# The opening of a hybrid decoder block: norm of x by token tile with ScalarE's root, and the first weight chunks loaded in pieces

## What was changed

Each tile now has its own chain. VectorE sums tile 0's squares and ScalarE tile 1's. VectorE forms mean plus eps, ScalarE takes its square root (activation Sqrt), VectorE takes the reciprocal and corrects it in three steps, then scales x in halves of 512 columns. TensorE turns tile 0's blocks as its halves come, then tile 1's. The fillers of keep_busy go from 24 to 14 and from 5 to 3. The copy of the norm weights' columns moves from VectorE to ScalarE. Chunk 0 is loaded as 2, 2 and 4 channel blocks, chunks 1 and 2 as two halves, issued right behind x instead of behind the small rows; chunk 2 is also split in halves. The turning of the small rows moves from behind block 2 to behind block 7 of chunk 0. The table warmed on ScalarE is that of Sqrt instead of Exp.

```diff
+            def load_halves(n):
+                for k, landed in ((slice(0, KT // 2), raw_early[n - 1]), (slice(KT // 2, KT), raw_in[n])):
+                    sp.dma_start(raw[n][:, k, :], chunk_source(n)[0][1][:, k, :]).then_inc(landed, 16)
...
-            for k, landed in ((slice(0, KT // 2), raw_first), (slice(KT // 2, KT), raw_in[0])):
+            for k, landed in ((slice(0, 2), raw_first), (slice(2, KT // 2), raw_second), (slice(KT // 2, KT), raw_in[0])):
                 sp.dma_start(raw[0][:, k, :], chunk_source(0)[0][1][:, k, :]).then_inc(landed, 16)
-            sp.wait_ge(n1_in, 16)
-            sp.wait_ge(vec_in, 96)
-            load_chunk(1)
+            sp.wait_ge(x_tile[1], 16)
+            load_halves(1)
+            load_halves(2)
             sp.dma_start(upper[:], c_upper).then_inc(const_in, 16)
-            load_chunk(2)
+            load_chunk(3)
...
-            nc.scalar.activation(warm[:], ones[:, 0:1], ACT.Exp)
+            nc.scalar.activation(warm[:], ones[:, 0:1], ACT.Sqrt)
+            act.wait_ge(root_in, 1)
+            nc.scalar.activation(scol["x"][:, 4:5], scol["x"][:, 0:1], ACT.Sqrt).then_inc(roots, 1)
             act.wait_ge(x_tile[1], 16)
-            nc.scalar.activation(xn_sb[:, 1, 512:], x_sb[:, 1, 512:], ACT.Square, accum_out=scol["c"][:, 2:3]).then_inc(xss, 1)
-            act.wait_ge(rstd_ready, 1)
-            nc.scalar.activation(xn_sb[:, 1, 0:512], x_sb[:, 1, 0:512], ACT.Copy, scale=scol["x"][:, 5:6]).then_inc(xn_done, 1)
+            nc.scalar.activation(xn_sb[:, 1, :], x_sb[:, 1, :], ACT.Square, accum_out=scol["c"][:, 2:3]).then_inc(xss, 1)
+            act.wait_ge(root_in, 2)
+            nc.scalar.activation(scol["x"][:, 5:6], scol["x"][:, 1:2], ACT.Sqrt).then_inc(roots, 1)
+            act.wait_ge(pre_pe, 1)
+            nc.scalar.activation(cols_b[:, ROW_N1:ROW_N1 + KT], ps[7][:, P + ROW_N1:P + ROW_N1 + KT], ACT.Copy).then_inc(n1_cols, 1)
...
+            def mean_square(t):
+                nc.vector.tensor_scalar(scol["x"][:, t:t + 1], scol["c"][:, t + 1:t + 2], 1.0 / D_MODEL, EPS,
+                                        ALU.mult, ALU.add).then_inc(root_in, 1)
+
+            def one_over_root(t):
+                square, root, part = (scol["x"][:, c + t:c + t + 1] for c in (0, 4, 6))
+                y = scol["x"][:, 2 + t:3 + t]
+                dve.wait_ge(roots, t + 1)
+                link(nc.vector.reciprocal(y, root))
+                link(nc.vector.scalar_tensor_tensor(part, square, y, y, ALU.mult, ALU.mult))
+                link(nc.vector.scalar_tensor_tensor(part, part, -10.0 / 3.0, part, ALU.add, ALU.mult))
+                nc.vector.scalar_tensor_tensor(y, part, 5.0, y, ALU.add, ALU.mult).then_inc(rstd_ready, 1)
+
+            def scale_x(t, c):
+                dve.wait_ge(rstd_ready, t + 1)
+                nc.vector.tensor_scalar(xn_sb[:, t, 512 * c:512 * c + 512], x_sb[:, t, 512 * c:512 * c + 512],
+                                        scol["x"][:, 2 + t:3 + t], 3.0 / 8.0, ALU.mult, ALU.mult).then_inc(xn_done, 1)
+
+            mean_square(0)
+            one_over_root(0)
+            scale_x(0, 0)
             dve.wait_ge(xss, TT)
...
+            mean_square(1)
+            scale_x(0, 1)
+            one_over_root(1)
+            scale_x(1, 0)
+            scale_x(1, 1)
...
-            keep_busy(24)
+            keep_busy(14)
             pe.wait_ge(ident_in, 16)
             pe.wait_ge(n1_in, 16)
             transpose(ps[7][:, P + ROW_N1:P + ROW_N1 + KT], rows_b[ROW_N1:ROW_N1 + KT, :], KT).then_inc(pre_pe, 1)
-            keep_busy(5)
-            pe.wait_ge(xn_done, TT)
-            to_channels(xn_sb, range(KT // 2), tr_ready)
-            pe.wait_ge(xn_late, 1)
-            to_channels(xn_sb, range(KT // 2, KT), tr_ready)
+            keep_busy(3)
+            for t in range(TT):
+                for c in range(2):
+                    pe.wait_ge(xn_done, 2 * t + c + 1)
+                    to_channels(xn_sb, range(c * KT // 2, (c + 1) * KT // 2), tr_ready if t == TT - 1 else None, (t,))
...
-                            if k == 2:
+                            if k == KT - 1:
                                 row_columns()
...
-                    if n == 1 and half == 0:
+                    if n in (1, 2) and half == 0:
```

More of the change, by code:

```diff
@@ L342, in hybrid_block @@
         early_hi, early_lo, cols_set = sem("early_hi"), sem("early_lo"), sem("cols_set")
-        raw_first = sem("raw_first")
-        rstd_ready = sem("rstd_ready")
+        raw_first, raw_second = sem("raw_first"), sem("raw_second")
+        root_in, rstd_ready = sem("root_in"), sem("rstd_ready")
+        roots = sem("roots")
+        raw_early = [sem(f"raw_early{i}") for i in range(2)]
         rows_cum, sel_done, et_masked = sem("rows_cum"), sem("sel_done"), sem("et_masked")
@@ L356, in hybrid_block @@
         pre_pe, pre_dve, pre_act = sem("pre_pe"), sem("pre_dve"), sem("pre_act")
-        xss, xn_done, xn_late = sem("xss"), sem("xn_done"), sem("xn_late")
+        xss, xn_done, n1_cols = sem("xss"), sem("xn_done"), sem("n1_cols")
         tr_ready, h_hi_done, h_lo_done = sem("tr_ready"), sem("h_hi_done"), sem("h_lo_done")
@@ L516, in _ @@
             sp.dma_start(wsm[:, :, 2 * HEADS:], wi[:, :, NGATE:NGATE + 3 * HEADS]).then_inc(small_in, 16)
-            for n in range(3, len(CHUNKS)):
+            for n in range(4, len(CHUNKS)):
                 load_chunk(n)
@@ L626, in _, with split_hi_halves @@
             act.dma_start(rows_b[ROW_PE:NROWS, :], cmp_pe[0].rearrange("c j d -> (c j) d")).then_inc(vec_in, 16)
+            def split_hi_halves(n):
+                act.wait_ge(raw_early[n - 1], 16)
+                if n >= NSPL:
+                    act.wait_ge(half_done, 2 * SPLIT[n - NSPL] + 2)
+                nc.scalar.activation(w_hi[n % NSPL][:, 0:KT // 2, :], raw[n][:, 0:KT // 2, :], ACT.Copy).then_inc(early_hi, 1)
+                act.wait_ge(raw_in[n], 16)
+                nc.scalar.activation(w_hi[n % NSPL][:, KT // 2:, :], raw[n][:, KT // 2:, :], ACT.Copy).then_inc(hi_done, 1)
             def split_hi(n):
                 if n not in SPLIT_NO:
+                    return
+                if n == 2:
+                    split_hi_halves(n)
                     return
@@ L646, in _ @@
                 if k == 2:
+                    act.wait_ge(raw_second, 16)
                     nc.scalar.activation(w_hi[0][:, 2:KT // 2, :], raw[0][:, 2:KT // 2, :], ACT.Copy).then_inc(first_hi, 1)
@@ L652, in _ @@
                 if k == 0:
-                    act.wait_ge(pre_dve, 2)
+                    act.wait_ge(n1_cols, 1)
                 nc.scalar.activation(h_hi[:, k, :], ps[2 + k // 2][:, (k % 2) * SEQ:(k % 2 + 1) * SEQ], ACT.Copy,
@@ L910, in _ @@
                 if n == 0:
-                    act.wait_ge(raw_in[1], 16)
-                    for k, done in ((slice(0, KT // 2), early_hi), (slice(KT // 2, KT), hi_done)):
-                        nc.scalar.activation(w_hi[1][:, k, :], raw[1][:, k, :], ACT.Copy).then_inc(done, 1)
+                    split_hi_halves(1)
                 else:
@@ L993, in link, with split_lo_halves @@
                 dve.wait_ge(dve_step, count[0])
+            def split_lo_halves(n):
+                for k, split, parts, done in ((slice(0, KT // 2), early_hi, n, early_lo), (slice(KT // 2, KT), hi_done, n + 1, lo_done)):
+                    dve.wait_ge(split, parts)
+                    nc.vector.tensor_tensor(w_lo[n % NSPL][:, k, :], raw[n][:, k, :], w_hi[n % NSPL][:, k, :].bitcast(f32),
+                                            ALU.subtract).then_inc(done, 1)
             def split_lo(n):
                 if n not in SPLIT_NO:
+                    return
+                if n == 2:
+                    split_lo_halves(n)
                     return
@@ L1034, in _ @@
             dve.wait_ge(x_tile[0], 16)
[L1035 to L1038, removed]
+            nc.vector.tensor_tensor_reduce(xn_sb[:, 0, :], x_sb[:, 0, :], x_sb[:, 0, :], 1.0, 0.0, ALU.mult, ALU.add,
@@ L1039, in _ @@
                                            accum_out=scol["c"][:, 1:2]).then_inc(xss, 1)
-            dve.wait_ge(xss, TT)
[L1041 to L1049, removed]
+            dve.wait_ge(xss, 1)
+            def mean_square(t):
+                nc.vector.tensor_scalar(scol["x"][:, t:t + 1], scol["c"][:, t + 1:t + 2], 1.0 / D_MODEL, EPS,
+                                        ALU.mult, ALU.add).then_inc(root_in, 1)
@@ L1050, in _ @@
+            scale_x(1, 0)
+            scale_x(1, 1)
+            dve.wait_ge(n1_cols, 1)
             for q in range(2):
@@ L1055, in _ @@
             h_low(0, ROW_N1, range(KT // 2, KT))
+            split_lo_halves(1)
             dve.wait_ge(pre_pe, 3)
             link(nc.vector.tensor_copy(cols_b[:, ROW_N2:], ps[7][:, P + ROW_N2:P + NROWS]))
[L1058 to L1063, removed]
             nc.vector.tensor_copy(cols_a[:], ps[7][:, 0:CONV * 24]).then_inc(cols_set, 1)
@@ L1495, in transpose, with to_channels @@
```

(32 more changed lines are left out.)

## The computation

```python
def rmsnorm(x, w):
    y = x * lax.rsqrt(jnp.mean(x * x, axis=-1, keepdims=True) + NORM_EPS)
    return y * w

h = rmsnorm(x, norm1_w[l])
proj = h @ w_in[l]
(gq, gk, gv, gz, ga, gb, nq, nkv, ngate, mgate) = jnp.split(proj, offsets, axis=-1)
y_a = gated_deltanet(gq, gk, gv, gz, ga, gb, ...)
y_b = native_sparse_attention(nq, nkv, ngate, ...)
gate_a, gate_b = jnp.split(jax.nn.sigmoid(mgate), 2, axis=-1)
x = x + (gate_a * (y_a @ w_proj_a[l]) + gate_b * (y_b @ w_proj_b[l])) @ w_out[l]
h2 = rmsnorm(x, norm2_w[l])
x = x + (jax.nn.silu(h2 @ w_gate[l]) * (h2 @ w_up[l])) @ w_down[l]
```

## Where the time went without the edit

| what | us |
|---|---|
| median of three runs | 569.02 |
| profiled execution, own time | 568.66 |
| profiled execution, span | 566.2 |
| PE busy (TensorE matmul) | 560.4, 99% |
| DVE busy (VectorE) | 388.0, 69% |
| ACT busy (ScalarE) | 308.5, 54% |
| share of the chain that ended last on PE | 96% |
| one linked small step of rsqrt: busy, start to start | 0.16, 0.20 |
| granted TensorE clock, every stretch up to 60 us | 1.00 |

### One profiled run, no edit

One profiled execution on the slowest core, in us unless ns is written; L12 is line 12 of the kernel. 1 busy time (PEld: TensorE's weight loads), 2 busy tenths in 40 slices (PEclk: granted clock), 3 DMA queues, 4 the chain that ended last, 5 costly groups with the idle time before them and its releaser, 6 DMA issues.

```text
span 566.2 us, 9673 instructions
## 1 busy us (share of the span) xinstructions
PE 560.4 (99%) x3815; PEld 491.3 (87%) x3815; DVE 388.0 (69%) x620; ACT 308.5 (54%) x522; POOL 71.7 (13%) x84
## 2 busy tenths in 40 slices
PE   9999999999999999999999999999999999999997
PEld 9999999887998898788888888898888888888885
DVE  5879988858574734899774565667666656657564
ACT  4768568716545546574745443465545455454541
POOL 3122210973610000026000000000000000000000
PEclk9999999999999999999999999999999999999999
DMA  7944586186896451443343465654657676656622
GB/s 232 316 153 150 154 224 222 52 269 190 216 228 207 150 182 42 149 149 99 127 174 124 152 220 166 196 159 150 198 174 221 157 216 187 184 171 202 194 104 74
DMA packets 97350, 98.16 MB, mean 173 GB/s; under 512 B 4834, under 2 KB 79767, under 8 KB 97306
## 3 DMA queue, kind: packets, MB, share of 16 engines
q1 hardware_dynamic: 94992, 93.63, 53.2%
q0 software_dynamic: 1808, 2.78, 2.6%
q10 hardware_dynamic: 506, 1.14, 0.5%
HBM read 96.39 MB, written 1.84 MB: 173 GB/s over the span
## 4 chain that ended last, share of the span: by engine, by line
PE 96%; DVE 2%; ACT 1%; issue 0%; DVEq 0%; POOL 0%; ACTq 0%; POOLq 0%
PE ps L1490 19%; PE ps L1492 18%; PE ps L1491 18%; PE ps L1602 14%; PE ps L1605 7%; PE ps L1495 5%; PE ps L1723 4%; PE ps L1886 2%; PE ps L1860 2%; PE ps L1508 2%; PE ps L1577 1%; PE ps L1749 1%; PE ps L1758 1%; PE ps L1883 1%; DVE out_sb L1483 0%; DVE w_lo L1001 0%
## 5 line engine op out<-in xcount | busy, mean ns | idle before, releaser
L1001 DVE TENSOR_TENSOR w_lo<-raw,w_hi 128x2048 fp32r<-128x2048 f32 x75 | 173.8, 2317 | 94.6 <-ACT w_hi L634 94.6
L634 ACT ACTIVATE w_hi<-raw 128x2048 fp32r<-128x2048 f32 x75 | 143.5, 1913 | 77.7 <-PE ps L1492 70.6
L1602 PE MATMUL ps<-h_both,w_hi 128*128 128x512 f32 x352 | 122.6, 397 | 0.3 <-issue 0.2
L1605 PE MATMUL ps<-h_both,w_lo 128*128 128x256 f32 x352 | 91.2, 279 | 0.3 <-DVE h_both L1027 0.3
L1602 PEld LDWEIGHTS ps<-h_both,w_hi 128*128 128x128 f32 x352 | 63.8, 188 | 14.0 <-issue 1.8
L1490 PE MATMUL ps<-w_hi,h_both 128*128 128x512 f32 (+1 forms) x192 | 70.9, 369 | 0.3 <-DVE zs L1344 0.2
L1605 PEld LDWEIGHTS ps<-h_both,w_lo 128*128 128x128 f32 x352 | 66.3, 188 | 4.1 <-issue 0.6
L1492 PE MATMUL ps<-w_hi,h_both 128*128 128x512 f32 (+1 forms) x192 | 68.1, 354 | 0.0
L1491 PE MATMUL ps<-w_lo,h_both 128*128 128x512 f32 (+1 forms) x192 | 68.0, 354 | 0.0
L1490 PE MATMUL ps<-h_both,w_hi 128*128 128x256 f32 x208 | 59.5, 286 | 0.2 <-issue 0.2
L1491 PE MATMUL ps<-h_both,w_hi 128*128 128x256 f32 x208 | 58.8, 283 | 0.0
(11 more groups left out here) (381 smaller groups left out, 971.5 us busy)
## 6 DMA issues: line engine op xcount, KB each, us to landing
raw<-in_w_in SPq DMA_DIRECT2D x31, 1024.0 KB, 5.3
raw<-in_w_gate SPq DMA_DIRECT2D x22, 512.0 KB, 4.0
raw<-in_w_up SPq DMA_DIRECT2D x22, 512.0 KB, 5.2
raw<-in_w_down SPq DMA_DIRECT2D x11, 1024.0 KB, 4.9
raw<-in_cmp_w SPq DMA_DIRECT2D x8, 1024.0 KB, 5.8
raw<-in_w_proj_a SPq DMA_DIRECT2D x4, 1024.0 KB, 5.0
raw<-in_w_proj_b SPq DMA_DIRECT2D x4, 1024.0 KB, 5.1
raw<-in_w_out SPq DMA_DIRECT2D x4, 1024.0 KB, 5.1
```

What stands on the lines that cost most here:

```text
L634: nc.scalar.activation(w_hi[s % NSPL][:], raw[RAW_OF[n]][:], ACT.Copy).then_inc(hi_done, 1)
L1001: nc.vector.tensor_tensor(w_lo[s % NSPL][:], raw[RAW_OF[n]][:], w_hi[s % NSPL][:].bitcast(f32), ALU.subtract).then_inc(lo_done, 1)
L1602: cross = lambda stop: pe.matmul(banks[part][:], hi[:, k, part * P:(part + 1) * P], h_both[:, :, k, :], start=(k == 0), stop=stop)
L1605: end = pe.matmul(banks[part][:, 0:SEQ], lo[:, k, part * P:(part + 1) * P], h_hi[:, k, :], start=False, stop=False)
```

## Forecast, written ahead of the run

A serial opening up to about 18 us was taken as the bound, its gain reaching the end nearly whole. The split of h starting 1.3 us earlier gave the sum of -1.3 us: 567.7 us, range 566.9 to 569.0.

## Timing with the edit

About level: a run takes 0.46% less time than it did.

The kernel after the change takes 566.49 us (median of four runs, 566.33 to 566.68), beside 569.0 us for the kernel before. The ratio is 0.9954 with a 95% interval of 0.9939 to 0.9968: 1.8 to 3.5 us less. The profiled execution took 566.37 us over a span of 564.5 us.

A forecast was written before the change was run, and what follows sets the result against it.

The forecast's parts named there:

- The direction: Whole kernel: faster by over 0.2% was given 0.65, within 0.2% 0.24, slower 0.11.
- The gain of 1.3 us: Opening: the split of h starts 1.3 us earlier, the first chunk ends at about 16.9 us; sum -1.3 us.
- The norm's chain: Opening: tile 0's first half scaled at about 7.3 us, both of tile 1's scalings done at 9.75, against 10.11 before.
- Starting 2 us earlier gives only part back: First chunk: turns end 2.0 us earlier, but h's split only 1.3, with ScalarE and VectorE feeding at their old pace.
- What the loads do: Chunks 1 and 2: halved loads remove an idle wait of ScalarE that bound nothing; no gain counted.
- What bounded the opening before: Up to about 18 us: a serial chain of x landing, norm, turning, split of normed x, first chunk of matmuls.
- The way to slower that was named: Between the tiles: TensorE with fewer fillers idles, drops to its lower level, time about 571 us; slower given 0.11.

## Review

### Why the prediction was wrong

It forecast 567.7 us with a range of 566.9 to 569.0; the kernel takes 566.5. The direction was right, and so was the norm's part of the opening. The gain of 1.3 us was half of the measured 2.5.

**The main cause.** The first chunk of matmuls ends 1.48 us earlier (16.74 us instead of 18.22), because x is turned and split earlier, and nothing behind it gives that back: products at 79.17 us before stand at 77.72 after, and the profiled span is 1.7 us shorter. In seven of eight profiles, of six kernels, the span goes on for 547.6 to 548.3 us behind the end of the first chunk; in the eighth, with the stall told below, for 549.2.

Each of three parts is needed for the whole gain. With the 24 and 5 fillers of TensorE put back, x is scaled by 9.15 us all the same, but TensorE is not free until 9.95, the first chunk ends at 18.49 and the kernel takes 569.7 us. With the loads put back, the first chunk ends at 17.97, the second starts at 18.03 instead of 16.74, and the kernel takes 567.9. With the norm and the turning put back, TensorE has nothing to do for 1.85 us, and the kernel takes 568.6 with spans of 565.6 at best against 564.2. The new loads in the kernel before, with nothing else changed, give 569.7. The opening had several bounds of nearly the same length: TensorE's fillers, the norm, and the first weights.

**The norm's chain, worked out step by step: right, a little long.** It was put at 7.3 us for tile 0's first half and 9.75 for all of x. The trace has 7.08 and 9.18. ScalarE's sum over 1024 columns took 1.04 + 0.18 us against an estimate of 1.3 (twice 0.63 less a fixed part is itself under 1.26), and tile 1 happened to land 0.26 us earlier, at 5.57 instead of 5.83. The h split was expected at 9.65 and came at 9.31, the end of the chunk at 16.9 and came at 16.74. This term was mis-sized by 0.2 us (1.3 against 1.48).

**Starting 2 us earlier gives only part back: right.** The first matmul of the chunk went from 12.01 to 9.93, 2.1 us, its end by 1.5, since ScalarE and VectorE feed it at their old pace.

**What the loads do: wrong.** The prediction held that the halved loads of chunks 1 and 2 remove a wait of ScalarE that bound nothing. That is right for the kernel before, where TensorE starts chunk 1 at 18.22 us, and not for an opening that is shorter. With the loads put back, chunk 1 landed at 15.5 us, and its rounding and subtraction could not let TensorE start it before about 17.9. The prediction also left out that chunk 0 comes in a smaller first piece: as part of half a chunk the first blocks landed at 10.0 us in that run, too late for the split of h at 9.31, but at 8.6 and 8.3 in two traces of the kernel before, which would have been in time. Which of the two new loads a run needs more was not separated; together they are worth 1.3 us of the span (565.8 us without them, 564.5 with them). That the end of the chunk came out near the forecast in spite of this was luck: both were in time, and neither had been looked at.

**What bounded the opening before: only in part.** It was taken to be the serial chain of norm and turning. In three profiles with the old norm and the old fillers, scaling ended at 10.03 to 10.11 us each time, but the fillers ended at 10.51, 10.19 and 9.99, and the chunk ended 7.7 us after the fillers each time.

**The step that put the time outside the range** is the base: 1.3 us were taken from 569.02 us as if every run of the kernel before had only its opening to lose. With the measured 1.48 the same sum gives 567.5, still 1.0 us above the measured time. The spans of the kernel before spread from 565.6 to 569.7 us over 56 runs, those of the kernel after from 564.2 to 564.9 over nine. Floor to floor the difference is 1.4 us, the opening's; median to median it is 1.8 to 1.9 in spans and 2.4 to 2.5 in times, so that some 0.4 us come from the spread of the spans and the rest from outside the span (a time is 2.2 us above its span at the median before, 1.8 to 2.0 after).

Of this excess one case was caught, when the kernel before was run again: a VectorE subtraction that took 4.90 us instead of 2.27 beside GpSimd's products, with 0.9 us of idle TensorE. Part of the spread is also the length of the first 48 fillers (7.70 and 8.01 us in the two profiles of the kernel before), and three of the longer runs had a mean granted clock of 0.997 or 0.998. Whether the rest is more of such stalls, why nine runs after spread so little, and what the time outside the span is, stays open; nothing was run on it.

**The way to slower that was named is real, and the change avoids it.** The rival was that TensorE with fewer fillers idles and falls to its lower level. With short fillers, the new loads and the old norm it did in the profiled run: 1.85 us idle, a granted clock of 0.50, sixteen turns in 3.55 us instead of 1.75. In the kernel after, tile 0's turns fall into that gap, TensorE is busy for all of 8 to 10 us, and the granted clock reads 1.00 in every stretch. The Trainium skill, page "TensorE: Matmul & The Clock Gate", section "What's actually happening", calls the lower level the default, which activity releases; the trace agrees, with the first fillers up to 582 ns long and later ones 275.

### What to carry to other kernels

When an opening is a race of several chains that end within half a microsecond, list for each engine and each first transfer when it is free or there, and expect that shortening one of them alone buys nothing: here each of three parts, taken back, cost 1.4 to 3.2 us of the median time, and the loads alone won none. A wait that binds nothing before a change can bind after it. Work that only keeps TensorE warm has to end when the real work comes, and it may be cut only by what real work replaces. Before a small gain is forecast from a median, look at how the base spreads: here its median span lay 0.7 us above its shortest, and the kernel after came out near its own shortest for reasons that the change does not name.

### What the runs showed of the hardware

- TensorE idle for 1.85 us, between 7.9 and 9.74 us and soon after it had come to full pace, was followed by a granted clock of 0.50 from 10 to 13 us in the profiled run. In five of the eleven runs of that kernel the mean clock was 0.996 or 0.997, in the others 0.999 or 1.0.
- The first 48 filler passes took 8.01, 7.70, 7.50 and 7.45 us in four profiles, with the granted clock given as 1.00 in all of them, although single passes took up to 582 ns with a median of 275: in the first microseconds the pass times tell the pace, the clock column does not.
- The first weights, issued at 2.1 us behind x, landed at 8.3, 8.6 and 10.0 us as half a megabyte in three traces, and at 7.5 to 8.2 as a quarter in five. One transfer can vary by more than the effect of its size.
- Beside GpSimd, the same VectorE subtraction took 2.27 us in seven profiles and 4.90 in one, and GpSimd's products 6.44 to 6.47 and 4.02.
